# Smaller pieces of side work between gathered rows, and the sample's rows one at a time

## The edit

The side work is cut finer and given new row numbers. Queries go list by list instead of in two halves, lists in two halves, pairs head by head, names side by side; the gate's product goes in 8 pieces of 2 instead of 4 pieces of 4; the sample's queries go in 16 chunks instead of 8. The ranking of each part begins up to 8 rows later and is spread over more rows. In the last step the sample's 8 rows, which stood in two groups of four ahead of rows 94 and 98, stand one by one ahead of rows 92, 94, ... 106. Their weights are made on ScalarE alone, each after its row's dot product, and TensorE adds each right behind the prompt row before it. The prompt's embedding product of the last step moves from rows 123 to 125 to rows 28 to 31, and the sample's from 22 to 24 to rows 82 to 86, its result in a place of its own. The sample's names stay at row 80, and its lists move from 70 to 74.

```diff
-GROUPS = 2
-SAMPLE_AT = (94, 98)
-CHUNKS = 8
+SAMPLE_AT = tuple(range(92, 92 + 2 * NB, 2))
+CHUNKS = 16
...
-    queries=(None, None, None, 4, 14), queries2=(None, None, None, 6, 16), q_copy=(None, None, None, 8, 18),
-    key_scores=(None, None, None, 9, 19), sc_copy=(None, None, 1, 10, 23), lists=(None, None, 5, 20, 36),
-    pairs=(None, None, 9, 25, 42), exp=(None, 0, 11, 27, 44), names=(None, 0, 13, 30, 48))
-RANK_AT = (30, 58, 86, 114)
-RANK_FIRST_AT = (46, 70, 92, 114)
-DELAY = dict(queries=0, queries2=3, q_copy=5, key_scores=6, sc_copy=8, lists=10, pairs=18, exp=20, names=26)
+    query0=(None, None, None, 4, 14), query1=(None, None, None, 4, 14), query2=(None, None, None, 6, 16), query3=(None, None, None, 6, 16),
+    q_copy=(None, None, None, 8, 18), key_scores=(None, None, None, 9, 19), sc_copy=(None, None, 1, 10, 23),
+    lists0=(None, None, 5, 20, 35), lists1=(None, None, 6, 22, 37), pairs0=(None, None, 8, 25, 40), pairs1=(None, None, 10, 27, 42),
+    exp=(None, 0, 11, 28, 44), names0=(None, 0, 13, 30, 45), names1=(None, 0, 14, 32, 48))
+RANK_AT = (38, 62, 86, 110)
+RANK_FIRST_AT = (42, 64, 87, 110)
+DELAY = dict(query0=0, query1=2, query2=4, query3=6, q_copy=8, key_scores=10, sc_copy=12, lists0=14, lists1=17, pairs0=20, pairs1=23,
+             exp=25, names0=26, names1=29)
...
                     if t == LAST and j in SAMPLE_AT:
                         pool.wait_ge(idxT_landed, 16)
-                        first = SAMPLE_AT.index(j) * NB // GROUPS
-                        for n in range(first, first + NB // GROUPS):
-                            gather(S_TURN[n], idxT[:, n:n + 1])
+                        n = SAMPLE_AT.index(j)
+                        gather(S_TURN[n], idxT[:, n:n + 1])
...
+            def sample_weight(n):
+                dot = dots8[:, n:n + 1]
+                act.wait_ge(dots8_ready, n + 1)
+                steps.link(nc.scalar.activation(dot, dot, ACT.Gelu))
+                act.wait_ge(gT_landed, 16)
+                steps.link(nc.scalar.activation(dot, dot, ACT.Copy, scale=gatesT[:, n:n + 1]))
+                nc.scalar.activation(w_cols[:, n, :], eye8[:, n, :], ACT.Copy, scale=dot).then_inc(cols_ready, 1)
...
+                    if t == LAST and j in SAMPLE_AT:
+                        sample_weight(SAMPLE_AT.index(j))
...
+            def choose_lists(q, p, half):
+                n, (head, heads) = part_no(q, p), parts_of(q)[p]
+                these = slice(half * heads, (half + 1) * heads)
+                if half == 0:
+                    dve.wait_ge(sc_copied, n + 1)
+                best16(scores.rearrange("p (a b) -> p a b", b=NKEY)[:, these, :], top[:, these, :], top_i[:, these, :], heads,
+                       n + 1 if half else None)
+                steps.link(nc.vector.tensor_copy(top_f[:, these, :], top_i[:, these, :]))
...
+                    for half in range(2):
+                        for qp in parts_at(t, j, f"lists{half}"):
+                            choose_lists(*qp, half)
+                        for qp in parts_at(t, j, f"pairs{half}"):
+                            choose_pairs(*qp, half)
+                    for side in range(2):
+                        for qp in parts_at(t, j, f"names{side}"):
+                            name_experts(*qp, side)
+                            if side and qp != (0, 1):
+                                normalise_gates(*qp)
...
-                        if j == 70:
+                        if j == 74:
                             sample_lists()
-                        if j == 75:
+                        if j == 77:
                             sample_pairs()
...
-                        for quarter in range(4):
-                            if j == 8 + 2 * quarter:
-                                gate_product(f, P, quarter // 2 * BANK, quarter % 2 * (KD // 2))
+                        for piece in range(8):
+                            if j == 8 + 2 * piece:
+                                gate_product(f, P, piece // 4 * BANK, piece % 4 * 2, 2)
...
+                    if t == LAST and j in SAMPLE_AT:
+                        n = SAMPLE_AT.index(j)
+                        pe.wait_ge(cols_ready, n + 1)
+                        if n == 0:
+                            pe.wait_ge(ple_copied, SAMPLE + 1)
+                        for c in range(0, D, BANK):
+                            last = nc.tensor.matmul(QB[0:NB, c:c + BANK], w_cols[:, n, :], v_row(S_TURN[n])[:, c:c + BANK],
+                                                    start=(n == 0), stop=(n == NB - 1))
+                        last.then_inc(s_added, 1)
```

More of the change, by code:

```diff
@@ L109, in count_turns @@
             if t == LAST and j in SAMPLE_AT:
-                first = SAMPLE_AT.index(j) * NB // GROUPS
-                for b in range(first, first + NB // GROUPS):
-                    sample[b], n = n, n + 1
+                sample[SAMPLE_AT.index(j)], n = n, n + 1
             turns[t, j], n = n, n + 1
@@ L937, in experts @@
         gatesT = take(NB)
-        dots8, gelu8, w8 = take(NB), take(NB), take(NB)
+        dots8 = take(NB)
         s_top_i, s_chosen = take(TOPK).bitcast(U32), take(TOPK).bitcast(U32)
@@ L1035, in load_p @@
             def load_p(f):
-                if order(f):
-                    sp.wait_ge(pT_ready, order(f))
+                if f:
+                    sp.wait_ge(pT_ready, f)
                 if f == SAMPLE:
@@ L1182, in take_pT @@
             def take_pT(f, R):
-                act.wait_ge(pT_ready, order(f) + 1)
+                act.wait_ge(pT_ready, f + 1)
                 nc.scalar.activation(pT[:, :, 0:R], QB[:, 0:2 * P].rearrange("p (k t) -> p k t", t=P)[:, :, 0:R],
@@ L1187, in take_ple @@
             def take_ple(f, R):
-                act.wait_ge(ple_ready, order(f) + 1)
-                act.wait_ge(y_ready, order(f))
-                nc.scalar.activation(ple[0:R, :], QB[0:R, :], ACT.Copy).then_inc(ple_copied, 1)
+                act.wait_ge(ple_ready, f + 1)
+                if f < SAMPLE:
+                    act.wait_ge(y_ready, f)
+                nc.scalar.activation(ple_rows(f, R), QB[0:R, :], ACT.Copy).then_inc(ple_copied, 1)
             def gate_sigmoid(f, R):
@@ L1233, in _ @@
                         x2_square(f, P)
-                    if t and j == 17:
+                    if t and j == 25:
                         gate_sigmoid(f, P)
-                    if j == 21:
+                    if j == 29:
                         rank_norm(q)
-                    if j == (40 if t == 0 else 28):
+                    if j == (40 if t == 0 else 36):
                         take_hT(q)
[L1240 to L1249, removed]
+                    if t < LAST:
+                        if j == 125:
+                            take_pT(t, P)
+                        if j == 127:
+                            take_ple(t, P)
+                    else:
+                        if j == 30:
+                            take_pT(LAST, P)
+                        if j == 33:
+                            take_ple(LAST, P)
+                        if j == 71:
@@ L1250, in _ @@
                             sample_queries()
-                        if j == 68:
+                        if j == 73:
                             sample_scores()
-                        if j == 77:
+                        if j == 78:
                             act.wait_ge(sg_shifted, 1)
                             nc.scalar.activation(s_gates[0:SLISTS, :], s_gates[0:SLISTS, :], ACT.Exp).then_inc(sg_exp, 1)
[L1256 to L1260, removed]
@@ new lines, in choose_pairs @@
+            def choose_pairs(q, p, half):
+                head, heads = parts_of(q)[p]
+                if half == heads:
+                    return
+                pairs = cand[:, half, :].rearrange("p (i j) -> p i j", j=TOPK)
+                out = best[:, head + half:head + half + 1, :]
+                steps.link(TT(pairs, top[:, 2 * half, :].unsqueeze(2).to_broadcast([P, TOPK, TOPK]),
+                              top[:, 2 * half + 1, :].unsqueeze(1).to_broadcast([P, TOPK, TOPK]), ALU.add))
+                best16(cand[:, half:half + 1, :], out, best_i[:, half:half + 1, :], 1, None)
+                picks = slice((head + half) * TOPK, (head + half + 1) * TOPK)
+                last = nc.vector.tensor_scalar(gates[:, q % 2, picks], out[:, 0, :], out[:, 0, 0:1], None, ALU.subtract)
+                if half == heads - 1:
+                    last.then_inc(gate_shifted, 1)
@@ L1322, in name_experts @@
+            def name_experts(q, p, side):
                 head, heads = parts_of(q)[p]
@@ L1328, in name_experts @@
                 by_head = flat_cand[:, 0:n * TOPK].rearrange("p (h k i) -> p h k i", k=TOPK, i=TOPK)
[L1329 to L1337, removed]
+                op, arg, number = ((ALU.logical_shift_right, 4, first_key), (ALU.bitwise_and, 15, second_key))[side]
+                steps.link(nc.vector.tensor_scalar(part_i[:, 0:n], flat_i, arg, None, op))
```

(125 more changed lines are left out.)

61 lines of the change are left out of this document (27 added, 34 removed).

## The computation

```python
def peer(h, w_pq, sub_keys, u_tab, v_tab):          # h (n, 1024)
    q = (h @ w_pq).reshape(n, 8, 2, 128)            # 8 heads
    s = jnp.einsum('nhpd,pkd->nhpk', q, sub_keys)   # 128 keys each
    s1, i1 = lax.top_k(s[:, :, 0], 16)              # "lists"
    s2, i2 = lax.top_k(s[:, :, 1], 16)
    cand = (s1[..., :, None] + s2[..., None, :]).reshape(n, 8, 256)
    cid = (i1[..., :, None] * 128 + i2[..., None, :]).reshape(n, 8, 256)
    top_s, pos = lax.top_k(cand, 16)                # "pairs"
    eid = jnp.take_along_axis(cid, pos, axis=-1)    # "names"
    g = jax.nn.softmax(top_s, axis=-1)
    act = jax.nn.gelu(jnp.einsum('nhkd,nd->nhk', u_tab[eid], h))
    return jnp.einsum('nhk,nhkd->nd', g * act, v_tab[eid])

x = x + peer(rmsnorm(x, norm_ffn), ...)
gate = jax.nn.sigmoid(rmsnorm(x, norm_ple) @ w_ple_gate)
y = x + (p @ w_ple_proj) * gate
```

## Baseline

| | before |
|---|---|
| median of 3 runs | 3319.91 us |
| profiled execution | 3319.23 us, span 3317.5 us |
| PE busy | 2632.3 us, 79% |
| DVE busy | 2502.0 us, 75% |
| ACT busy | 1235.3 us, 37% |
| POOL busy | 1007.4 us, 30% |
| DMA traffic | 1144.78 MB, of which gathers (queue q0) 1082.20 MB |
| gathers (L1106) | 1032, median 11.4 us from issue to landing |
| chain that ended last | DMA 32%, PE 29%, DVE 14% |

### Its profile

One profiled execution on the slowest core, in us unless ns is written; L12 is line 12 of the kernel. 1 busy time (PEld: TensorE's weight loads), 2 busy tenths in 40 slices (PEclk: granted clock), 3 DMA queues, 4 the chain that ended last, 5 costly groups with the idle time before them and its releaser, 6 DMA issues.

```text
span 3317.5 us, 28433 instructions
## 1 busy us (share of the span) xinstructions
PE 2632.3 (79%) x8010; PEld 1305.8 (39%) x8010; DVE 2502.0 (75%) x5715; ACT 1235.3 (37%) x3552; POOL 1007.4 (30%) x1072
## 2 busy tenths in 40 slices
PE   6898898777877887788778877877788877789658
PEld 3545444333433443343334333433343334336213
DVE  4889884898877777778777877777778777775545
ACT  2332323343353335333533343334333433353323
POOL 1000000333333333333333333333333333333331
PEclk8999998888998889888988898889888888888889
DMA  6010004999999999999999999999999999999986
GB/s 205 20 35 22 26 29 159 415 419 419 407 402 420 413 406 407 420 409 406 408 420 410 408 409 420 406 409 412 419 405 409 405 417 399 406 402 396 411 328 264
DMA packets 169959, 1144.78 MB, mean 345 GB/s; under 512 B 21376, under 2 KB 25072, under 8 KB 36688
## 3 DMA queue, kind: packets, MB, share of 16 engines
q0 software_dynamic: 148608, 1082.20, 79.8%
q1 hardware_dynamic: 21208, 60.94, 5.2%
HBM read 1133.85 MB, written 10.72 MB: 345 GB/s over the span
## 4 chain that ended last, share of the span: by engine, by line
DMA 32%; PE 29%; DVE 14%; ACT 4%; issue 3%; POOL 1%; ACTq 0%; POOLq 0%; DVEq 0%
DMA arena<-in_peer_uv_dram,arena 32%; PE VA L1559 19%; DVE arena L1354 5%; PE QB L1539 4%; PE QB L1590 4%; DVE arena L1291 2%; DVE arena L1288 1%; POOL arena L1106 1%; DVE XP L1365 1%; ACT arena L1173 1%; DVE arena L1332 1%; DVE arena L1334 1%; DVE arena L1335 1%; DVE arena L1295 1%; PE QB L1598 1%
## 5 line engine op out<-in xcount | busy, mean ns | idle before, releaser
L1559 PE MATMUL VA<-arena 128*128 128x512 f32 x3232 | 1692.2, 671 | 588.2 <-ACT arena L1173 547.2
L1354 DVE CUSTOM_DVE_ANT_0 arena<-arena,HP 128x1024 f32<-128x1024 f32 x1024 | 1229.0, 1218 | 600.1 <-DMA arena<-in_peer_uv_dram,arena 593.4
L1106 POOL DMA_INDIRECT arena<-in_peer_uv_dram,arena x1032 | 985.9, 955 | 1731.2 <-PE VA L1559 1142.6
L1559 PEld LDWEIGHTS VA<-arena 128*128 128x128 f32 x3232 | 649.9, 212 | 1517.4 <-ACT arena L1173 820.1
L1163 ACT ACTIVATE arena<-arena 128x1 f32<-128x1 f32 x1024 | 204.1, 199 | 1271.2 <-DVE arena L1354 1256.1
L1173 ACT ACTIVATE arena<-ident,arena 128x128 f32<-128x128 f32 x808 | 324.3, 401 | 77.5 <-ACT arena L1166 1.9
L1166 ACT ACTIVATE arena<-arena 128x1 f32<-128x1 f32 x1024 | 301.5, 294 | 33.4
L636 DVE SCALAR_TENSOR_TENSOR arena<-arena 128x128 f32<-128x128 f32 x960 | 273.4, 347 | 7.9
L1365 DVE SCALAR_TENSOR_TENSOR XP<-arena,XP 128x1024 f32<-128x1024 f32 x208 | 267.2, 1285 | 14.6 <-ACT arena L1166 14.4
L1539 PEld LDWEIGHTS QB<-arena 128*128 128x128 f32 x2048 | 252.3, 201 | 41.5 <-issue 41.5
L1539 PE MATMUL QB<-arena 128*128 128x128 f32 x2048 | 250.2, 283 | 2.7 <-PEq L203 2.7
(11 more groups left out here) (208 smaller groups left out, 1504.2 us busy)
## 6 DMA issues: line engine op xcount, KB each, us to landing
arena<-in_peer_uv_dram,arena POOLq DMA_INDIRECT x1032, 11.4
arena<-x SPq DMA_DIRECT2D x17, 512.0 KB, 8.0
arena<-in_x_prompt_dram SPq DMA_DIRECT2D x16, 512.0 KB
arena<-in_peer_wq_dram SPq DMA_DIRECT2D x8, 1024.0 KB, 14.3
arena<-in_w_in_dram SPq DMA_DIRECT2D x8, 896.0 KB, 12.7
x<-arena SPq DMA_DIRECT2D x8, 512.0 KB
arena<-in_w_ple_gate_dram SPq DMA_DIRECT2D x1, 4096.0 KB, 29.1
arena<-sample_h SPq DMA_DIRECT2D x8, 512.0 KB, 20.7
```

Source lines behind the costliest of these rows:

```text
L1106: nc.gpsimd.indirect_dma_start(rows[slot(turn)], None, peer_uv, bass.IndirectOffsetOnAxis(ap=index, axis=0)).then_inc(landed[slot(turn)], 16)
L1354: nc.vector.tensor_tensor_reduce(out=u_row(turn), in0=u_row(turn), in1=HP[:, :], scale=1.0, scalar=0.0, op0=ALU.mult, op1=ALU.add, accum_o ...
L1559: last = nc.tensor.matmul(VA[:, c:c + BANK], diag[:, n % DIAGS, :], v_row(turn)[:, c:c + BANK], start=v_turn(k) == 0, stop=v_turn(k) == PE ...
```

## Forecast, written ahead of the run

The prediction took the gathers to bound the kernel, with VectorE and TensorE having slack on the mean. Its terms summed as 3319.9 - 13 - 7 + 1 = about 3301 us, range 3272 to 3322.

## On the chip

Faster: a run takes 1.0% less time than it did.

The changed kernel takes 3282.61 us (median of 4 runs, 3279.73 to 3284.42) against 3317.52 us before in the same session: 34.9 us less, a ratio of 0.9899 with a 95% interval of 0.9883 to 0.9915.

The account below looks back on a forecast made before the run.

Parts of the forecast that it names:

- The bound: Where the change acts, the gathers bound the kernel; removing work from VectorE and TensorE, which have slack, would buy nothing.
- The steady steps: DMA dips in eight steps, some 50 us of shortfall; a fifth to a third won back, 10 to 17 us, likeliest 13.
- The last step: Around the sample's rows: removed group holes, set against a longer index wait, give a net gain of 7 us.
- the groups' holes: In the last step, behind the sample's two groups of four rows; single rows should remove about 12 us.
- the wait for the sample's indices: GpSimd's 9.8 us wait in the last step grows by up to 5 us, as the first sample row moves earlier.
- the end: After the last landing: the 30 us there stay.
- The start: Before the first row: more dependent VectorE steps cost 1 or 2 us.
- the other side: Last step: alternating rows and the gates' transfer blocking ScalarE add 20 us, dips stay: 3340 us; chance 0.06 slower by over 0.5%.

## Afterwards

### Why the prediction was right in direction and too small

**Main cause.** The gathers bound this kernel, at about 420 GB/s whenever the queue is full. A gather can only be issued when one of 8 ring slots is free, and a slot is freed at the end of a chain: dot product on VectorE, weight on ScalarE, addition on TensorE or VectorE, all in program order. A long block of other work on VectorE stops the chain, and the queue runs thin. Cutting VectorE's work into pieces with rows between them, and setting the sample's rows one by one instead of in two groups of four, won the time. With only VectorE's pieces put back to back the changed kernel took 3302.3 instead of 3282.6 us (+19.7); with only the sample's eight rows put back in two groups of four it took 3297.7 (+15.1). That the two sum to 34.8 of the 34.9 us won is partly chance: with the query products coarse as well the first figure is 25.4, and 5.8 us of the 19.7 lengthen a wait behind the sample's lists to 21.3 us, a length that no wait of the kernel before had there (8.5 us at most).

**The bound: right.** The prediction said that the gathers bound the kernel and that nothing is gained from removing work. VectorE's busy time rose by 41.9 us while the kernel became 34.9 us faster, and the steady rate went from 411 to 417 GB/s with a DMA share of 1.0 in both. The Trainium skill, page "HBM Reference", section "Specifications (TRN2)", puts a core that streams alone at about 425 GB/s and at about 358 when its neighbour streams too; the full slices here stand at 415 to 425, so the trace agrees with the first.

**The steady steps: right mechanism, mis-sized term.** The prediction read a shortfall against 420 GB/s of about 7 us per 320 us, 50 us in all (its own figure gives 58 for eight steps of 331 us, 50 for seven), and took a fifth to a third of it, 13 us. The seven steps gained 22.9 us. The shortfall fell from 7.6 to 3.9 us per step, a half. The fraction was a guess, made without sorting the dips by row number. Sorted, three of the four dips of a step (5.4 us) lay where the names of one part, a block of 5.8 us on VectorE, stood two rows ahead of the next part's query products on TensorE, and the new kernel has only 0.3 us left there. The fourth, at the start of a step, grew from 2.6 to 3.7 us. Two more reasons that could have been right are out as the whole account: the query products alone (put back coarse: 3280.8 us, no loss) and the row numbers alone (with VectorE's pieces and the queries coarse at the new row numbers, the seven steps take 2321.6 us, as before, 2319.4).

What length and place each did to the three dips is less clear. With VectorE's pieces back to back at the new row numbers the seven steps lost 17.6 us, but at the start of a step (5.7 us of shortfall instead of 3.7); the three places kept 0.9 us. With the queries coarse as well, 2.5 us came back there, against 5.4 before. So the cutting won the time, while at the three places the new row numbers removed a part of the dips too, and the start of the step took more. Fine pieces at the old row numbers would tell the two apart, and were not run.

**The last step: two terms mis-sized.** The prediction took 12 us for the groups' holes; with the sample's rows back in groups the kernel lost 15.1 us as a whole and 18.8 us of the last step's issue time. It expected the wait for the sample's indices to grow by up to 5 us and set that against the gain, net 7 us. The wait went from 9.8 to 9.0 us, though two turns fewer are left for it: the index load took 15.5 us from issue (3119.05) to the gather that it released (3134.56), against 22.9 us before (3140.62 to 3163.47). The step that failed here is the assumption that the load lands no earlier when the first sample row moves up. The load landed 0.2 us after the last gather that GpSimd had issued ahead of the wait (3134.30 and 3134.13 us), and an earlier sample row means fewer gathers ahead of it: with the sample's rows in groups again, the first at 94, the same load took 20.6 us and the wait was 11.8. (In the kernel before it landed 2.1 us ahead of the last such gather.) The last step's issue time fell by 14.7 us, twice the net that was forecast, and the end shrank by another 4.3 us, of which 3.4 are a shorter landing of the last gather (6.1 us instead of 9.6).

**What it did not see: a cost inside the change.** The sample's lists moved from row 70 to row 74 and its pairs only from 75 to 77, so the transfer between them has three rows instead of five, and it is now issued 18 us after the eight loads of the sample's h (34 us before), from the same engine. It took 18.2 us instead of 6, and landed at 3101.84 us, 1.4 us after the last of the eight (3100.49); before, that last load had landed 2.5 us after the transfer's issue. From the timelines of the changed kernel, the transfer's issue, and VectorE waiting for it:

```profile
3065.21 4.71 SPq L1079 DMA_DIRECT2D arena<-sample_h  x8
3083.62 0.57 SPq L1081 DMA_DIRECT2D arena<-arena  x1
```

```profile
3101.87 0.42 DVE L1417 TENSOR_TENSOR arena<-arena 64x256 f32<-64x256 f32 x1 [7.94 <-DMA arena<-arena]
```

GpSimd sat idle for 15.5 us behind it. That is the likely source of the 4 us that the last step's other moves lost; no run took this wait away, so it is argued and not shown.

**The start, the end and the other side: about as said.** The first gather is issued 2.4 us later (1 to 2 were expected). The 30 us from the last landing to the end stayed (29.1). The prediction's way to a slower kernel had the transfer of the sample's gates hold up ScalarE. That, which was the way to 3340 us, did not happen: the transfer landed 2.2 us after its issue, and GpSimd's longest wait behind the single rows was 7.7 us.

**Left open.** How much the finer gate product brings was not tried. At the start of a step the first head's pairs now stand ahead of the addition that empties the accumulator, and TensorE waits 11.35 us for it instead of 6.11. Lines of TensorE in the kernel before and in the changed one:

```profile
1917.49 3.77 PE L1559 MATMUL VA<-arena 128*128 128x512 f32 x4 [6.11 <-DVE arena L1375]
```

```profile
1914.04 3.78 PE L1573 MATMUL VA<-arena 128*128 128x512 f32 x4 [11.35 <-DVE arena L1394]
```

The one dip of 3.7 us per step that remains is at this place; putting the pairs behind that addition was not tried.

### What to carry to other kernels

When a ring of buffers feeds a saturated queue and is freed through several in-order engines, look at the longest uninterrupted block of other work on the engine at the head of that chain, not at its busy share: here the share went up and the time down. Sort the dips of the transfer rate by the program's own position (row of the step) before sizing a gain; that shows which blocks cause them, and whether two must meet. Sort them again after each experiment: here the lost time came back, but at another row. Rows that hold slots should be released one by one, as here a group that held half the ring left holes of 17.3 and 15.2 us behind it.

### What the runs showed of the hardware

The cost of long blocks is not additive. The names back in one block cost 7.0 us, the lists and pairs in one block each 7.3 us, all together 19.7 us (4.0, 2.5 and 17.6 us in the seven steps ahead of the last); coarse query products cost nothing by themselves (-1.9 us, within the runs' spread) and 5.8 us on top of VectorE's pieces back to back.

A stall of the chain also costs TensorE its clock. After VectorE's names in the kernel before, TensorE had been idle for 5.0 us, and two windows of that kernel (start:end, length, busy time of PE, PEld, DVE, ACT, POOL, granted clock as a share of 2.4 GHz, DMA share, GB/s) show the lower of its two levels, 1.2 GHz, for the first 3.5 us of catching up:

```profile
2199.00:2206.50 7.50, 2.15 (x5) 0.85 (x6) 7.16 (x16) 1.20 (x4) 0.00 (x0) 0.90 1.01 421
2206.50:2210.00 3.50, 3.50 (x5) 1.43 (x6) 3.50 (x7) 1.93 (x7) 1.87 (x2) 0.50 1.01 421
```

Four matmuls then took 3.78 us (from 2206.33 us) instead of 1.98 (from 2199.36 us). The Trainium skill, page "TensorE: Matmul & The Clock Gate", section "HAM oscillation — how this bites in real kernels", says that gaps in TensorE's work throttle it so that the next burst starts slow; the rows above agree. The mean matmul of the rows fell from 671 to 654 ns with the change, as fewer such gaps would make it; no run shows that link by itself.

A small transfer's time depends on what is queued around it: the same copy of the sample's lists (8 KB) took 6.0 us from issue to landing in the kernel before and 18.2 us in the changed one, where five of the eight 512 KB loads issued ahead of it on the same engine were still under way at its issue and it landed 1.4 us after the last of them. The load of the sample's indices landed 0.2 us after the last of the gathers issued by then, 15.3 us after its own issue in the changed kernel and 20.3 us with two more rows issued ahead of the wait.
